# Ten pairs of merge-gate blocks by seven products for eight, in a one-core fp32 kernel

**Profile.** One profiled execution on the slowest core, in us unless ns is written; L12 is line 12 of the kernel. 1 busy time (PEld: TensorE's weight loads), 2 busy tenths in 40 slices (PEclk: granted clock), 3 DMA queues, 4 the chain that ended last, 5 costly groups with the idle time before them and its releaser, 6 DMA issues.

```text
span 2463.0 us, 30546 instructions
## 1 busy us (share of the span) xinstructions
PE 2310.5 (94%) x13044; PEld 1181.9 (48%) x13044; DVE 952.6 (39%) x1726; ACT 487.5 (20%) x869; POOL 0.2 (0%) x4
## 2 busy tenths in 40 slices
PE   6999999799999998988899999999999999999697
PEld 1354345444444443436544444437884447545445
DVE  4548663311111113675311111136752446223474
ACT  1347200211111112021211111111112321113501
POOL 0000000000000000000000000000000000000000
PEclk9999999899999999999899999999999999999899
DMA  7603425499999993561799999962221221122051
GB/s 272 232 27 111 154 94 199 194 416 427 427 428 428 427 426 136 220 233 61 332 414 427 428 427 428 427 255 84 79 93 52 84 70 29 41 84 94 30 188 69
DMA packets 69363, 556.99 MB, mean 226 GB/s; under 512 B 10505, under 2 KB 11017, under 8 KB 37291
## 3 DMA queue, kind: packets, MB, share of 16 engines
q1 hardware_dynamic: 62784, 538.76, 54.7%
q10 hardware_dynamic: 6444, 16.28, 1.7%
HBM read 544.53 MB, written 10.49 MB: 225 GB/s over the span
## 4 chain that ended last, share of the span: by engine, by line
PE 80%; DVE 13%; ACT 3%; DMA 3%; issue 1%; ACTq 0%; SPq 0%; DVEq 0%
PE bank L215 78%; DMA fast_w<-in_w_in 2%; PE bank L218 1%; DVE residual L1622 1%; ACT scores_t L3080 0%; DVE wring L1496 0%; DVE max L1495 0%; DVE squares L1590 0%; DVE fast_s L1992 0%; DVE fast_s L1994 0%; DVE fast_s L1991 0%; DVE fast_s L1993 0%; ACT squares L1584 0%; DMA wmod<-in_w_mod 0%; DVE residual L536 0%
## 5 line engine op out<-in xcount | busy, mean ns | idle before, releaser
L215 PE MATMUL bank<-normed,wring 128*128 128x512 f32 (+2 forms) x1392 | 579.2, 603 | 3.9 <-ACT normed L1804 2.1
L215 PE MATMUL bank<-experts,wring 128*64 128x512 f32 x1792 | 390.9, 593 | 0.0
L215 PEld LDWEIGHTS bank<-normed,wring 128*128 128x128 f32 (+1 forms) x1392 | 229.7, 182 | 286.3 <-issue 277.0
L1590 DVE TENSOR_TENSOR squares<-squares,bank 128x512 f32<-128x512 f32 x32 | 22.0, 688 | 656.1 <-ACT squares L1584 656.1
L215 PEld LDWEIGHTS bank<-experts,wring 128*64 128x64 f32 x1792 | 127.1, 137 | 256.4 <-issue 256.1
L215 PE MATMUL bank<-experts,hs_t 128*64 128x512 f32 x896 | 223.2, 594 | 0.0
L215 PEld LDWEIGHTS bank<-experts,hs_t 128*64 128x64 f32 x896 | 71.2, 137 | 140.3 <-issue 138.6
L1622 DVE SCALAR_TENSOR_TENSOR residual<-bank,mods,residual 128x512 f32<-128x512 f32 x128 | 96.1, 751 | 94.9 <-PE bank L215 88.0
L215 PE MATMUL bank<-rms,y 128*128 128x512 f32 x256 | 125.5, 609 | 4.9 <-ACT y L1716 2.7
L215 PEld LDWEIGHTS bank<-pick,h_tm 128*128 128x128 f32 x896 | 104.1, 192 | 11.5 <-issue 8.6
L1584 ACT ACTIVATE squares<-bank 128x512 f32<-128x512 f32 x32 | 19.1, 597 | 454.9 <-PE bank L215 454.9
(11 more groups left out here) (576 smaller groups left out, 2491.7 us busy)
## 6 DMA issues: line engine op xcount, KB each, us to landing
experts<-in_exp_w SPq DMA_DIRECT2D x168, 2048.0 KB, 20.1
normed<-in_exp_w SPq DMA_DIRECT2D x24, 2048.0 KB, 24.2
wring<-in_w_in SPq DMA_DIRECT2D x52, 512.0 KB, 3.6
wmod<-in_w_mod SPq DMA_DIRECT2D x16, 1024.0 KB, 8.0
residual<-in_w_mod SPq DMA_DIRECT2D x16, 1024.0 KB, 7.3
cf_wmod<-in_w_mod SPq DMA_DIRECT2D x16, 1024.0 KB, 5.7
fast_w<-in_w_in SPq DMA_DIRECT2D x30, 512.0 KB, 4.4
wring<-in_cf_w SPq DMA_DIRECT2D x20, 512.0 KB, 3.6
```

The lines of the kernel that those rows point to most:

```text
L215: return self.nc.tensor.matmul(out, lhsT, rhs, start=start, stop=stop, skip_group_check=True)
L1590: k.vec(v.tensor_tensor(m.hs[:, e, :], m.hs[:, e, :], k.bank[3 - 2 * e][:, :], ALU.mult), f"{m.name}.hs{i}.{e}")
```

**Old kernel.**

| | us |
|---|---|
| median of 3 runs | 2459.57 (2455.1 to 2463.62) |
| the profiled execution | 2464.3 |
| its span | 2463.0 |
| PE busy | 2310.5 (94%) |
| DVE busy | 952.6 (39%) |
| ACT busy | 487.5 (20%) |

**Task.**

```
h = rmsnorm(x, norm_gain)
proj = h @ w_in                      # 1024 -> 30 blocks of 128 mixer columns, some small ones, and merge
(gdn_qkv, gdn_a, gdn_b, gdn_z, sg_u, sg_v, sg_z, rw, rw_z,
 nsa_q, nsa_kv, nsa_g, nsa_z, merge) = jnp.split(proj, IN_OFFSETS, axis=-1)
ys = (gated_deltanet(...), spatial_gating(...), rwkv7_time_mix(...), native_sparse_attention(...))
gates = jnp.split(jax.nn.sigmoid(merge), N_MIXERS, axis=-1)     # 4 x 1024 columns
mixed = gates[0] * (ys[0] @ w_branch[0])
for i in range(1, N_MIXERS):
    mixed = mixed + gates[i] * (ys[i] @ w_branch[i])
return x + mixed @ w_out
```

**Modification.** The 32 gate blocks are now made in four ways, in this order: 8 as four more pairs by seven products at the end of the projection (`AHEAD`), 9 by filler steps as before in the preparation (`share_of` lets 36 of its 68 places through; the others stay empty), then one plain block and 6 pairs by seven products behind the recurrence and the keys stage (`NFAST`; a pair is 7 steps of 4 matmuls of 128x256), and the last 2 plainly. In the keys stage every fourth place stays empty (`most_of`). A pair on the filler also has steps on DVE's list now, which had none, and other ones on ACT's.

```diff
+EARLY, FAST = 17, 18
+NFAST = 6
+LATE = FAST + 2 * NFAST
+AHEAD = 4
+def share_of(filler, steps, of):
+    for n in range(of):
+        if (n + 1) * steps // of > n * steps // of:
+            next(filler)
+        yield
+def most_of(filler):
+    for n in itertools.count():
+        if n % 4 != 3:
+            next(filler, None)
+        yield
...
-    for i in range(1, NPAIRS):
+    for i in range(1, NPAIRS + AHEAD):
         a = k.bank[2 * (i % 2)]
+        if i > NPAIRS:
+            ahead_scalar(k, m, i - 1)
         s.wait_ge(*k.at(f"w2.a{i}"))
...
+def ahead_scalar(k, m, i):
+    s, j, rest = k.nc.scalar, 2 * (i - NPAIRS), fast_rows(k, m, i)[:, T // 2:]
+    s.wait_ge(*k.at(f"w2.out{i}"))
+    k.act(s.activation(rest, rest, ACT.Sigmoid))
+    for e in range(2):
+        s.dma_start(k.a["gates"][j + e], k.SQ[:, e, :]).then_inc(*k.up(f"gate{e}", f"gates.stored{j + e}", 16))
...
+def gate_pair_tensor(k, g, i):
+    for e in range(2):
+        t.wait_ge(*k.at(f"gates.pw{i}.{e}"))
+    t.wait_ge(*k.at(f"gates.c11.{i - 1}" if i else f"gates.open{FAST - 2}"))
+    product(a[:, LOW], w0[:, 0:4, :], H[:, 0:4, LOW])
+    yield
+    t.wait_ge(*k.at(f"gates.s{i}"))
+    product(a[:, UPPER], g.s[:, 1, :, :], g.t[1], False).then_inc(*k.up("tensor", f"gates.a{i}"))
+    yield
+    t.wait_ge(*k.at(f"gates.rows{i - 1}" if i else f"gates.open{FAST - 1}"))
+    product(b[:, LOW], g.s[:, 0, :, :], g.t[0])
+    yield
+    product(b[:, UPPER], g.s[:, 2, :, :], g.t[2], False).then_inc(*k.up("tensor", f"gates.b{i}"))
+    yield
+    t.wait_ge(*k.at(f"gates.u{i}"))
+    product(a[:, LOW], w0[:, 4:8, :], H[:, 4:8, LOW], False).then_inc(*k.up("tensor", f"gates.c{i}"))
+    yield
+    t.wait_ge(*k.at(f"gates.c22.{i}"))
+    t.wait_ge(*k.at(f"gates.s4.{i}"))
+    product(b[:, LOW], g.s[:, 3, :, :], H[:, 4:8, UPPER], False)
+    yield
+    product(b[:, UPPER], w1[:, 4:8, :], g.t[3], False).then_inc(*k.up("tensor", f"gates.d{i}"))
+    yield
...
+def open_pair_scalar(k, g, i):
+    s.wait_ge(*k.at(f"gates.rows{i}"))
+    k.act(s.activation(across, across, ACT.Sigmoid))
+    for e in range(2):
+        s.dma_start(k.a["gates"][j + e], g.rows[:, e, :]).then_inc(*k.up(f"gate{e}", f"gates.stored{j + e}", 16))
...
+def gate_pair_vector(k, g, i):
+    if i:
+        gate_rows_vector(k, g, i - 1)
+    gate_sum_vector(k, g, i, 3)
+    yield
+    yield
+    v.wait_ge(*k.at(f"gates.p{i}"))
+    k.vec(v.tensor_tensor(g.u, g.p, a[:, UPPER], ALU.add), f"gates.u{i}")
+    yield
+    yield
+    v.wait_ge(*k.at(f"gates.b{i}"))
+    for e in range(2):
+        v.wait_ge(*k.at(f"gates.stored{FAST + 2 * i - 2 + e}"))
+    k.vec(v.tensor_tensor(c22, g.u, b[:, UPPER], ALU.add))
+    k.vec(v.tensor_tensor(c22, c22, b[:, LOW], ALU.add), f"gates.c22.{i}")
+    # then the sums 0, 1, 2 of the next pair's weights, one at each of the last three steps
...
-    filler, d = Gates(k, "tensor"), Deltas(k, m)
-    spatial_tensor(k, m, filler)
-    weave(filler, gdn_prepare_tensor(k, m, filler), rwkv_prepare_tensor(k, m))
-    filler.rest()
+    filler, d = gates_tensor(k, m.gates), Deltas(k, m)
+    some = share_of(filler, 4 * (EARLY - 2 * AHEAD), 4 * EARLY)
+    spatial_tensor(k, m, some)
+    weave(some, gdn_prepare_tensor(k, m, some), rwkv_prepare_tensor(k, m))
+    next(some)
...
-    weave(filler, keys_tensor(k, m), gdn_finish_tensor(k, m), rwkv_finish_tensor(k, m))
+    weave(most_of(filler), keys_tensor(k, m), gdn_finish_tensor(k, m), rwkv_finish_tensor(k, m))
```

More of the change, by code:

```diff
@@ L2085, in early_scalar @@
     yield
+ORDER = [NPROJ + 8 * q + m for m in range(KD) for q in range(4)]
+EARLY, FAST = 17, 18
+NFAST = 6
+LATE = FAST + 2 * NFAST
 class Gates:
[L2092 to L2116, removed]
-            self.full = j
@@ new lines, in gate_tensor @@
+def gate_tensor(k, g, j):
+    t, b, w = k.nc.tensor, k.bank[(3, 7)[j % 2]], g.block(k, j)
+    t.wait_ge(*k.at(f"gates.w{j}"))
+    if j == LATE:
+        t.wait_ge(*k.at(f"gates.c11.{NFAST - 1}"))
+    elif j == LATE + 1:
+        t.wait_ge(*k.at(f"gates.rows{NFAST - 1}"))
+    elif j >= 2 * AHEAD + 2:
+        t.wait_ge(*k.at(f"gates.open{j - 2}"))
+    for c in range(KD):
+        ins = k.mm(b[:, :], w[:, c, :], k.H[:, c, :], c == 0, c == KD - 1)
+        if c == KD - 1:
+            ins.then_inc(*k.up("tensor", f"gates.mm{j}"))
+        if c % 2:
+            yield
@@ new lines, in gate_pair_tensor, with product @@
+def gate_pair_tensor(k, g, i):
+    t, H, a, b = k.nc.tensor, k.H, k.bank[3], k.bank[7]
+    w0, w1 = g.w[i % 2][:, 0, :, :], g.w[i % 2][:, 1, :, :]
+    def product(dst, w, x, start=True):
+        for c in range(4):
+            ins = k.mm(dst, w[:, c, :], x[:, c, :], start and c == 0, c == 3)
+        return ins
+    for e in range(2):
[20 more added lines that the diff above has]
+    yield
@@ new lines, in gates_tensor, with open_scalar @@
+def gates_tensor(k, g):
+    for j in range(2 * AHEAD, FAST):
+        yield from gate_tensor(k, g, j)
+    for i in range(NFAST):
+        yield from gate_pair_tensor(k, g, i)
+    for j in range(LATE, len(ORDER)):
+        yield from gate_tensor(k, g, j)
+def open_scalar(k, g, j):
+    s, row = k.nc.scalar, g.rows[:, j % 2, :]
+    s.wait_ge(*k.at(f"gates.mm{j}"))
+    s.wait_ge(*k.at(f"gates.stored{j - 2}"))
+    k.act(s.activation(row, k.bank[(3, 7)[j % 2]][:, :], ACT.Sigmoid), f"gates.open{j}")
+    s.dma_start(k.a["gates"][j], row).then_inc(*k.up(f"gate{j % 2}", f"gates.stored{j}", 16))
@@ L2980, in attention_tensor @@
     for _ in range(4):
-        next(filler)
+        next(filler, None)
     turned_weights_tensor(k, m, 0)
-    filler.all()
+    all_steps(filler)
     mixed_tensor(k, m, 0)
```

209 lines of the change are left out of this document (157 added, 52 removed).

**Predicted.** PE, busy for 94% of the span, was taken as the bound, with the preparation a chain its filler just covers; +51 - 25 - 6 = +20 us on 2464.3 gave 2484, less 4.7 to the median 2480 us, range 2462 to 2494.

**Outcome.** New time over old: 1.0127, so slower.

The changed kernel takes 2490.91 us (median of 4 runs, 2485.98 to 2494.38) against 2458.44 us before: slower, ratio 1.0127, 95% interval 1.0106 to 1.0149. A second set of 4 runs, beside other variants, gave 2486.73 us, ratio 1.0111 (1.0086 to 1.0137). The forecast was 2480 us, the range 2462 to 2494. Both medians are inside the range; the first lies above the band that the prediction gives to the forecast itself (2472 to 2487), the second at its upper edge.

What follows compares the result with a forecast made beforehand.

Steps and rivals of the forecast that it cites:

- rival (c): In the recurrence: DVE and ACT taking turns in order stall it, +10 on the forecast, 2490 us; 0.20 together with (d).
- The four pairs, +51: At the projection's end: four more pairs of 12.8 us each make it 51 us longer.
- rival (d): At the projection's end: the new pairs wait for weights behind the stores, +4, inside the range; 0.20 together with (c).
- The preparation, -25: In the preparation: 29.8 of the 55.0 us of removed filler are given back, so it gets 25 us shorter.
- spatial gating: First part of the preparation, 11 steps to 5: ends 2 us earlier for 10.3 us removed, 8.3 given back.
- to the first rows: Preparation, up to the first rows of the gated recurrence, 21 steps to 11: 9.3 us given back.
- to the second rows: Preparation, up to the second head pair's rows, 15 steps to 8: 5.6 us given back.
- to the levels: Last part of the preparation, 21 steps to 12: 6.6 us given back, with the clock.
- 4 us in all: In the preparation: slow clock behind six or seven waits in place of two, most swallowed by another wait, costs 4 us.
- Recurrence, 0: In the recurrence: 32 steps before and after, DVE's new work hidden by about 1 us, so no change.
- Keys stage and attention, -6.2: Keys stage and attention: five filler steps fewer save 8.6 us, a later sigmoid and a further wait cost 2.4.
- the sixth step: At the attention's start: one of six saved filler steps, worth 0 because PE waits for ACT there anyway.

Runs made afterwards that it cites:

- rows of their own: The changed kernel, with separate rows for the results of the first three of the four new pairs, so no pair waits for stores; 2485.64 us, ratio 1.0108.
- the pairs alone: Only the four pairs at the projection's end added to the kernel before, without pairs by seven products behind the recurrence; 2487.82 us, ratio 1.0120.
- steps placed: The changed kernel with the same 36 filler steps of the preparation on other places, the long waits filled; 2467.87 us, ratio 1.0042.
- run with two pairs and placed steps: The changed kernel with 2 pairs in place of 4 and its 52 filler steps on chosen places, 20 ahead of long waits; 2474.77 us, ratio 1.0069.

**Why the prediction was right, point by point.**

The direction and the mechanism came out: the projection grows by the four pairs, the preparation gets shorter by less than half of the filler taken out of it, the part behind gains a little. The size is less exact than the range makes it look. From the third pair on the two profiles differ by +28.0 us, not +20: 5.4 more in the four pairs, 3.5 less saved in the preparation, 2.1 in the levels, and 2.7 more gained behind them. That the first median, 2490.91 us, is the number of rival (c) (2490) is chance; the stall of (c) was not there.

**What bounds.** That the preparation is a chain that its filler just covers is shown by the kernel that keeps the filler beside the four pairs: 55 us of filler are worth 25 us. The eight steps in place of four between bonus and rows, 0.9 us longer in all, show it link by link.

**The four pairs, +51.** This is the term that was missed most: it measured 56.4 and 55.2 us in the changed kernel's two profiles. The price of a pair was right: two pairs cost 25.7 us, and four with rows of their own 50.8 and 51.2. What was put at nothing is the store of the results, with up to 1.3 us for each of three pairs in the range. In the kernels that share the rows, PE's wait at the fourth pair is 2.0 to 2.1 us, and the four pairs cost 51.6 (the pairs alone), 54.0, 55.2, 56.4 and 58.1 us. The fourth pair takes 14.4 us where the products behind that wait run at full speed, 15.3 to 16.0 where they are slow, and 12.6 to 12.7 with rows of their own. My rival (d) had weights waiting behind stores, +4. The size was right, but the wait is of DVE for the store itself, and it goes with rows of their own.

**The preparation, -25.** It was -21.5 in the profile. Part by part, given back: spatial gating 9.2 (8.3 predicted), to the first rows 10.4 (9.3), to the second rows 6.0 (5.6), to the levels 7.9 (6.6). All four came out a little larger, and the sum is 33.5 for 29.8. Two terms were sized too small. One is the load of `sg_w`, "1.5 us later or more": it is 2.1 us later against the end of the pairs (6.6 in place of 4.5). The other is the clock, "4 us in all", of which the parts as written name only half a microsecond. From the rows after (8.73 us for 16 records against 7.03, 1.97 for 1.15, 5.11 for 3.70, 3.64 and 3.54 for 1.98, 1.98 for 1.15, and at 1922.73 to 1927.10, 1942.90 and 2054.89) the excess over full-clock rows is some 12 us, against 4.0 in before: 8 us more. How much of that excess falls into waits and costs nothing, no run isolates, so that the clock accounts for the rest of the 3.7 us is an estimate. The windows show the lower level in just these stretches (length, busy by engine, granted clock):

```profile
1986.60:1989.00 2.40, 2.39 (x33) 2.28 (x34) 2.06 (x3) 0.32 (x1) 0.00 (x0) 0.50 0.00 0
...
2008.50:2012.00 3.50, 3.50 (x6) 1.16 (x4) 3.19 (x5) 0.00 (x0) 0.00 (x0) 0.52 0.00 0
2021.80:2025.00 3.20, 3.20 (x8) 0.97 (x4) 0.00 (x0) 0.59 (x1) 0.00 (x0) 0.55 0.02 5
```

The chain from bonus to rows, 16.3 us "whatever PE does", measured 16.8; the wait there, 6 to 9 us, was 7.09; the mean clock, below 0.94, was 0.91. The rule of the Trainium skill that I weighed (page TensorE: Matmul & The Clock Gate, section Why this matters for your kernels), by which only the longer gaps harm, would have made the loss smaller. The trace does not bear it out: the products were slow behind the 2.38 us of the earlier trace rows already, and at 2008.49 with nothing but a wait of 1.13 us in the 13 us ahead of them. But the same wait stands at the same place in before, and there the clock stayed full (1.00 in the third window of the earlier trace rows), so a wait's length alone does not tell:

```profile
1968.35 1.13 PE L215 MATMUL bank<-proj_small,consts 4*128 4x512 f32 x4 [1.13 <-DVE delta_aq L2149]
...
2006.35 1.13 PE L216 MATMUL bank<-proj_small,consts 4*128 4x512 f32 x4 [1.13 <-DVE delta_aq L2365]
```

(the first line is of before, the second of the changed kernel).

**Recurrence, 0.** A chunk is 11.3 us before and after (94.0 us of window in both); rival (c) did not happen, although DVE is busy for 43.7 us there in place of 18.6.

**Keys stage and attention, -6.2.** Counted from the end of the recurrence to the end of the keys stage as in the earlier trace rows, it is 50.2 us in place of 56.5, as the prediction had it ("about 50"), and the attention's start, to the first `scores_t,vs`, is 12.4 us in both, so the sixth step was worth nothing there, also as predicted. In the table's terms the stage is 8.3 us shorter, the wait for the squares 2.15 longer (5.00 against 2.85; 1.9 predicted). Putting the squares first, which takes that sigmoid out of the way, brought 5.7 us more in the medians (2455.31 to 2447.99, less the 1.6 by which before's own median fell).

**What I had not seen.** My walk took each step by its own wait. Two costs are not of that form: that removing steps moves the ends of blocks, and with them the sigmoids, along ACT's list (5 us between two kernels that differ in nothing else), and that the even spread left the long waits half filled. The second looks the larger: the same work on other places was worth 19 us of the preparation, what the sigmoids moved with it included. In the changed kernel's own sum they did not show as an error; with two pairs in place of four the same method expected 7 to 12 us slower than before, and it was 18.

**Still open.** The preparation of the run with two pairs and placed steps is 11 us longer than the number of steps says, of which about 5 are traced. The levels were 1.4 to 2.4 us longer than before in ten profiles and 0.3 to 0.8 in three, with unchanged code; why is open, and they are counted in no term. The 3.0 us that the rest of the attention is shorter are in no term either: it took 188.1 to 194.1 us in the profiles with the same code there, so they are no more than its spread.

**What to carry to other kernels.**

A filler step in a long wait cost next to nothing here (0.9 us for four steps of 1.72), and moving steps from between a chain's links into its long waits gave 19 us with the same number of steps; before thinning a filler, find the longest chains without PE and keep the steps there. The count of steps outside the waits is no formula, though: with two pairs it missed by 11 us. When a filler step carries work of a second engine, that work moves along that engine's list as well: put it behind the chain's next link, and not between functions that need another table. A change made of two parts deserves a run of each: here one part gained 4 us and the other lost 28.

**What the runs showed of the hardware that was not expected.**

- The granted clock did not follow the length of the last wait: it was 0.50 in the stretch 1986.60 to 1989.00 behind a wait of 7.09 us, but also 0.52 in 2008.50 to 2012.00 with only 1.13 us ahead, where before's clock stayed full behind the same wait. At the fourth new pair the two products behind waits of 2.08 and 2.09 us took at most 1.99 us (the pairs alone, steps placed), those behind 2.12 us 2.82 and 2.79.
- A sigmoid between exponentials costs ACT 1.28 us of table load on each side of its 0.60 us, with the store's issue 3.6 us in all.
- Identical code ahead of the projection took 6.3 us less in one profiled execution than in another, a quarter of the effect that was to be read; a stage table tells this apart, two spans do not.
